# Reordering early loads and buffer hand-overs in an encoder block on eight cores

## What was changed

x's last part is issued behind chunk 10 in the queue's order of the program (chunks 11 and 12 now stand behind it). ScalarE and VectorE split chunk 4 ahead of x's part 2, and chunk 5 ahead of part 3. The ring may use the memory of `kv_high[0]` and `kv_x[0]` (two buffers, one of them new to the ring: `LEFT_GATE_SLOT`) and one high-part buffer as soon as 7 chunks are used, where it waited for 8. Chunk 11 goes to the buffer `X_SLOT`. The GLU's bias rows are loaded at chunk 12 in place of 16, the gates' at chunks 27 and 38 in place of 10 and 43, and GpSimd spreads the gates' first row after the GLU's.

```diff
-XT_LOAD_AFTER = {1: 1, 7: 2, 12: 3}
+XT_LOAD_AFTER = {1: 1, 7: 2, 10: 3}
-KV_AT = (None, 1, 3, 4)
+KV_AT = (None, 1, 4, 5)
...
-BGLU_LOAD_AT = 16
+BGLU_LOAD_AT = 12
-GATE_LOAD_AT = (10, 43)
+GATE_LOAD_AT = (27, 38)
@@ def plan_slots():
-            + [(-1, 14), (-1, 15)]
+            + [(-1, 14), (-1, BGLU_LOAD_AT - 1)]
...
-            + [(V_END - 1, 41)]
+            + [(V_END - 2, GATE_LOAD_AT[1] - 2)]
...
-            + [(V_END - 1, N_CHUNKS)] * N_HIGH
+            + [(V_END - 2, N_CHUNKS), (V_END - 1, N_CHUNKS)]
             + [(V_END - 1, V_END - 1)]
-            + [(V_END - 2, TURN_C_AT[0] - 1)])
+            + [(V_END - 3, TURN_C_AT[0] - 1)]
+            + [(V_END - 2, GATE_LOAD_AT[0] - 2)])
+LEFT_GATE_SLOT = SQUARES_SLOT + 1
@@ def plan_ring():
+        if c == BGLU_LOAD_AT - 1:
+            slot = X_SLOT
@@ SyncE, load(c, src)
-                elif KV_SLOT <= s < KT_SLOT:
+                elif s in (GATE_SLOT, LEFT_GATE_SLOT, HIGH_SLOT):
+                    sp.wait_ge(chunk_used, V_END - 1)
+                elif KV_SLOT <= s < GATE_SLOT:
                     sp.wait_ge(chunk_used, V_END)
@@ GpSimd
-            pool.wait_ge(bgate_loaded, 16)
-            pool.partition_broadcast(gates[0][0:LOC, :], ...).then_inc(bgate_spread, 1)
...
-            pool.wait_ge(bgate_loaded, 16 * 2)
-            pool.partition_broadcast(gates[1][0:LOC, :], ...).then_inc(bgate_spread, 1)
+            for w in range(2):
+                pool.wait_ge(bgate_loaded, 16 * (w + 1))
+                pool.partition_broadcast(gates[w][0:LOC, :], ...).then_inc(bgate_spread, 1)
@@ ScalarE, at the chunks of GATE_LOAD_AT
-                    act.wait_ge(chunk_used, C_OF["v", 0, 2] + 1)
-                    if w == 1:
-                        act.wait_ge(chunk_used, GATE_FREE)
+                    act.wait_ge(chunk_used, (LEFT_GATE_FREE, GATE_FREE)[w])
```

More of the change, by code:

```diff
@@ L305 @@
 GATE_FREE = max(c for c in range(MIX_C) if RING_SLOT[c] == GATE_SLOT) + 1
+LEFT_GATE_FREE = max(c for c in range(MIX_C) if RING_SLOT[c] == LEFT_GATE_SLOT) + 1
 X_FREE = max(c for c in range(MIX_C) if RING_SLOT[c] == X_SLOT) + 1
@@ L357, in build @@
                    + [r_kv_slot, r_kv_slot + 8 * KB, r_gates[1]] + [r_kt, r_v, r_att, r_k]
-                   + [r_high + s * CHUNK * 4 for s in range(N_HIGH)] + [r_v, r_cn])
+                   + [r_high + s * CHUNK * 4 for s in range(N_HIGH)] + [r_v, r_cn, r_gates[0]])
         w_raw = [at(f"w_raw{s}", [CHUNK], F32, o) for s, o in enumerate(slot_at)]
@@ L734, in _ @@
                 root(k_rstd[:, heads], k_ms[:, heads]).then_inc(k_rstd_ready, 1)
-            pool.wait_ge(bgate_loaded, 16)
-            pool.partition_broadcast(gates[0][0:LOC, :], gates[0][0:1, :], channels=LOC).then_inc(bgate_spread, 1)
             pool.wait_ge(q_ms_ready, 1)
@@ L743, in _ @@
                                      channels=LOC).then_inc(bglu_spread, 1)
-            pool.wait_ge(bgate_loaded, 16 * 2)
-            pool.partition_broadcast(gates[1][0:LOC, :], gates[1][0:1, :], channels=LOC).then_inc(bgate_spread, 1)
+            for w in range(2):
+                pool.wait_ge(bgate_loaded, 16 * (w + 1))
+                pool.partition_broadcast(gates[w][0:LOC, :], gates[w][0:1, :],
+                                         channels=LOC).then_inc(bgate_spread, 1)
             pool.wait_ge(var_copied, 1)
```

## What the kernel has to compute

```python
h = rmsnorm(x, norm_mix_g)                        # x: 512 x 2048, float32
z = h @ w_in + b_in                               # w_in: 2048 x 8192
q, k, v, cv, gates = split(z, [1024, 1536, 2048, 4096])
a = attention(rope(norm(q)), rope(norm(k)), v) @ w_attn_o    # 8 query, 4 key heads
u, ug = split(cv)
c = silu(layernorm(depthwise_conv31(u * sigmoid(ug)))) @ w_conv_o
g_a, g_c = split(sigmoid(gates))
x = x + (g_a * a + g_c * c) @ w_out
h2 = rmsnorm(x, norm_ffn_g)
gt, val = split(h2 @ w_ffn_up)                    # 2048 x 11264
x = x + (silu(depthwise_conv3(gt)) * val) @ w_ffn_down
y = rmsnorm(x, norm_final_g)
```

## Baseline

| what | value |
|---|---|
| time, median of 3 runs | 768.37 us (766.97 to 769.3) |
| the profiled execution's own time | 775.98 us |
| its span, slowest core (core 7) | 773.7 us; the 8 cores 757.7 to 773.7 |
| TensorE busy | 712.3 us (92%) |
| VectorE, ScalarE, GpSimd busy | 191.4, 156.6, 33.9 us |
| DMA moved | 246.48 MB, mean 319 GB/s over the span |
| chain that ended last | PE 54%, DMA 28%, issue 14% |

### Its profile

The page is one execution under the profiler, slowest core; times in us unless marked ns, Lnnn a source line. Parts: engine busy times, 40 slices in busy tenths (PEclk is TensorE's granted clock), DMA queues, the critical chain, the costliest instruction groups (busy, mean ns, idle before and its releaser), DMA issues.

```text
span 773.7 us, 9870 instructions; the slowest of 8 cores (757.7 to 773.7 us)
## 1 busy us (share of the span) xinstructions
PE 712.3 (92%) x4256; PEld 299.1 (39%) x4256; DVE 191.4 (25%) x372; ACT 156.6 (20%) x337; POOL 33.9 (4%) x35
## 2 busy tenths in 40 slices
PE   4996999989999999999999997888787899999996
PEld 3875873323333322222334342333232333332353
DVE  4654250236974212312111011010101010101011
ACT  5534161234520153212111001010101010101001
POOL 0310221010010000000000000000000000100000
PEclk9998999999999999999999999999999988888887
DMA  9999639999999999999999999999999999999993
GB/s 264 281 339 332 218 113 302 339 337 339 345 336 341 341 338 327 338 334 332 338 343 330 336 338 339 339 335 335 340 339 338 337 332 341 341 342 335 340 327 100
DMA packets 36189, 246.48 MB, mean 319 GB/s; under 512 B 4258, under 2 KB 5612, under 8 KB 6765
## 3 DMA queue, kind: packets, MB, share of 16 engines
q1 hardware_dynamic: 35008, 244.34, 93.8%
q10 hardware_dynamic: 1138, 1.51, 0.9%
HBM read 245.31 MB, written 0.52 MB: 318 GB/s over the span
## 4 chain that ended last, share of the span: by engine, by line
PE 54%; DMA 28%; issue 14%; DVE 2%; POOL 1%; ACT 1%; SPq 0%; POOLq 0%; DVEq 0%; ACTq 0%
PE bank L1426 27%; DMA w_raw<-w_up_dram 22%; PE bank L1437 8%; PE bank L1461 4%; PE bank L1462 3%; PE bank L1463 3%; DMA g_fin<-g_final_dram 3%; PE bank L1446 3%; PE bank L1683 2%; DMA kv_x<-xt_all_dram 2%; PE bank L1481 1%; DMA w_raw<-w_in_dram 1%; PE bank L1510 1%; PE bank L1529 1%; DVE kv_low L1124 0%
## 5 line engine op out<-in xcount | busy, mean ns | idle before, releaser
L1437 PE MATMUL bank<-w_raw,h_plain 128*66 128x512 f32 x352 | 167.1, 635 | 9.7 <-DMA w_raw<-w_up_dram 9.7
L1426 PE MATMUL bank<-w_raw,loc_xg 128*32 128x512 f32 (+1 forms) x1344 | 149.7, 599 | 2.7 <-DVE glu L1144 2.7
L1683 PE MATMUL bank<-w_raw,f_u 128*64 128x256 f32 x704 | 91.5, 410 | 20.4 <-DMA w_raw<-w_down_dram 20.4
L1437 PEld LDWEIGHTS bank<-w_raw,h_plain 128*66 128x66 f32 x352 | 50.2, 146 | 119.9 <-issue 118.2
L1446 PE MATMUL bank<-w_raw,h_plain 128*64 128x512 f32 x352 | 87.5, 638 | 3.6 <-DMA w_raw<-w_up_dram 3.5
L1426 PEld LDWEIGHTS bank<-w_raw,loc_xg 128*32 128x32 f32 (+1 forms) x1344 | 39.7, 104 | 98.5 <-issue 93.9
L1683 PEld LDWEIGHTS bank<-w_raw,f_u 128*64 128x64 f32 x704 | 51.7, 145 | 59.6 <-DMA w_raw<-w_down_dram 20.6
L1461 PE MATMUL bank<-w_high,kv_high 128*128 128x512 f32 x128 | 52.8, 412 | 18.4 <-DVE w_low L1117 10.0
L1365 DVE TENSOR_SCALAR f_sum<-f_near,par 128x64 f32<-128x64 f32 x44 | 10.8, 310 | 232.3 <-ACT f_near L1051 232.3
L1041 ACT ACTIVATE f_gate<-bank,gate_scale 66x512 f32<-66x512 f32 x11 | 7.5, 682 | 244.6 <-PE bank L1437 244.6
L1463 PE MATMUL bank<-w_high,kv_low 128*128 128x512 f32 x128 | 52.0, 406 | 0.0
(11 more groups left out here) (167 smaller groups left out, 459.3 us busy)
## 6 DMA issues: line engine op xcount, KB each, us to landing
w_raw<-w_up_dram SPq DMA_DIRECT2D x88, 1024.0 KB, 34.4
w_raw<-w_in_dram SPq DMA_DIRECT2D x63, 1024.0 KB, 17.8
w_raw<-w_down_dram SPq DMA_DIRECT2D x43, 1024.0 KB, 34.1
w_raw<-w_out_dram SPq DMA_DIRECT2D x16, 1024.0 KB, 32.4
w_raw<-w_attn_o_dram SPq DMA_DIRECT2D x8, 1024.0 KB, 22.5
w_raw<-w_conv_o_dram SPq DMA_DIRECT2D x8, 1024.0 KB, 24.0
kv_x<-xt_all_dram SPq DMA_DIRECT2D x3, 1024.0 KB, 15.3
kv_x<-xt_all_dram SPq DMA_DIRECT2D x2, 512.0 KB, 7.4
```

What stands on the lines that cost most here:

```text
L1426: ins = pe.matmul(bank[2 * home + g % 2][rows, :], tokens[:, k0 + kk, QUARTER * third:QUARTER * third + n], w_raw[RING_SLOT[c]][:, block_c ...
L1437: ins = pe.matmul(ps, tokens[:, k0 + kk, :], w_raw[RING_SLOT[c]][:, block_cols(kk)], start=first and kk == 0, stop=last and kk == KQ - 1)
L1683: ins = pe.matmul(bank[n][OWN * s:OWN * s + OWN, 0:SIDE_W], own[:, kk, :], w_raw[RING_SLOT[c]][:, a:a + SIDE_W], start=False, stop=last an ...
```

## Measured

New time over old: 0.9884, so faster.

The changed kernel takes 759.44 us (median of 4 runs, 757.98 to 759.95) against 768.05 us for the kernel before on the same chip. The ratio is 0.9884, 95% interval 0.9863 to 0.9906: 8.6 us faster, about half of the 18 us forecast and 0.4 us above the range.

A forecast was written before the change was run, and what follows sets the result against it. The DMA was taken to bound the late kernel, so its early gain moves the end: 16 to 18 us from the pause, up to 2 us just behind it, summed as 768.4 - 18 = 750.4 us; predicted 750.5, range 744 to 759 us.

The forecast's parts named there:

- Late in the kernel the DMA sets the pace: From 500 to 600 us: the DMA moves 338 GB/s without a pause while TensorE is busy 82 of 100 us.
- The key and value chunks did end sooner: Before chunk 8: x's last part lands about 6 us sooner, both splits are done before; TensorE reaches chunk 8 11.5 us earlier.
- TensorE's 8.4 us of waits on chunk splits: Key and value chunks: splits stand behind x's tiles on ScalarE, the longer wait, 5.9 us, behind a late part of x.
- its clock there: TensorE's granted clock from 57 to 80 us, 0.79 before, should stay up, worth about 3 us.
- The hole from 80 to 116 us: DMA idle there, about 20 us lost; 2 to 4 us of pause expected to remain, a gain of 16 to 18 us.
- the loss that was called small: At 150 to 200 us: DMA gains about 5 us more than TensorE, so loads in flight, 12.8 us deep, get shallower.
- about 4 MB through the buffers opened at chunk 7: Last 11 us of the key and value stage: three buffers open at chunk 7, so about 4 MB can flow.
- the rows would come in time: Bias rows, at their moved load places, arrive before they are needed; no time was counted for them.
- The squares' buffer: In the key and value stage: this buffer was said to be asked for by chunk 20.
- The rival: Gate chunks and attention: ring runs dry, ScalarE blocks at chunks 27 and 38, TensorE stalls 20 us and more; 772 us, chance 0.03.
- Its first half: Through the gate chunks: the ring, with two buffers given back to the bias rows sooner, runs dry.

## Review

### Why the direction was right and the size twice too large

The change was forecast to save 18 us (750.5 us, range 744 to 759) and saved 8.6 us (759.44 us).

**What held.** Late in the kernel the DMA sets the pace. From 500 to 600 us it moves 338 GB/s before and 341 after without a pause, with TensorE busy for 81 to 82 of 100 us, so what counts is how far the DMA is when that stage begins. The key and value chunks did end sooner. x's last part lands 7.0 us after its issue on core 2, where it took 10.6 us (on core 7 5.1 us, where it took 12.3). TensorE's 8.4 us of waits on chunk splits (core 7) are gone, its clock there holds 1.00 from 57 to 80 us where it was 0.79, and chunk 8 starts 10.4 us sooner in the mean of the cores (forecast 11.5). The hole from 80 to 116 us closed: 343 GB/s in the mean of the cores where it was 170, and 301 with x's move and the reordered splits alone. By 160 us the DMA was 5.2 MB ahead, 15.4 us at 338 GB/s, against 16 to 18 us forecast.

**What failed: the loss that was called small.** The forecast saw that the DMA would gain more than TensorE and that the loads in flight, 12.8 us deep on core 7, would get shallower, and it put this into the sum as nothing. It cost about 5 us. Of the 18 us forecast, 15.4 us were there at 160 us, 10.7 us at 230 us and 8.6 us at the end. While TensorE works on chunks 26 to 36, every load of chunks 43 to 53 waits for the chunk 17 places earlier, before and after the change. The DMA cannot be further ahead than these buffers allow: from 150 to 200 us SyncE waited on core 2 for nothing but chunks to be used. The loads there became 6.5 us deep (before 8.9), the queue ran dry for moments and the rate from 160 to 230 us fell to 297 GB/s (before 323). Over the 8 cores the lead shrank from 5.2 to 3.6 MB, that is to 10.7 us. That is about TensorE's own lead: behind the first GLU group core 2 goes on at 153.4 us where it went on at 164.3 us.

**The main cause of the measured gain is that TensorE finishes the keys and values some 10 us sooner.** With x's move and the reordered splits alone the kernel took 0.9869 of the time before, the whole gain. With the earlier buffers and the moved bias rows alone it took 0.9995, although by 160 us it had moved 3.0 MB more than before: at 230 us it stood at 68.1 MB against 68.2. The forecast counted on about 4 MB through the buffers opened at chunk 7. The 3.0 MB, some 9 us of DMA, were real bytes, and they were worth nothing at the end. Further runs point the same way. A TensorE stall of up to 6.1 us just ahead of the tight stretch, the wait for the GLU's bias row, taken away, brought the ratio from 0.9884 (0.989 measured again) to 0.9835. One buffer fewer in it brought 0.9918 against 0.989 on the same chip, with intervals that touch.

**A second miss that cost nothing.** The forecast named one pause of the DMA and did not ask what the queue holds while x's last part waits for its buffer. Chunks 11 and 12 were what filled it. With both behind x's part the DMA on core 2 fell to 92 GB/s from 50 to 57 us (315 before), and in the mean of the cores to 270 GB/s from 50 to 80 us (331 before), 1.8 MB or 5.4 us that the forecast did not have. With x's last part put back behind chunk 12 this hole was gone (336 GB/s on core 2 from 50 to 57 us), and yet the kernel was slower, 0.9938 of the time before, as chunk 8 started 2.8 us later; by 160 us the DMA had moved as much with the hole as without it (50.2 and 50.1 MB). Ahead of the stretch limited by buffers, this pause of the DMA was free and a delay of TensorE was not.

**A third miss: the bias rows.** The forecast said that the rows would come in time. The GLU's row is asked for at 113 us on core 2, but TensorE waited 5.3 us for it, as before (5.7 us). GpSimd spreads it only behind q's root (the power operation on q's mean squares), and sits idle for 13.5 us between the two. As the kernel before had the same wait, it took nothing from the 8.6 us; with the row spread first the gain would have been some 4 us larger.

**A misread detail.** The squares' buffer is asked for by chunk 21 and not by chunk 20, by the plan of buffers. No run shows an effect of it.

**The rival** in the forecast, that blocked bias loads would make the kernel slower (772 us), did not come about. Its first half, a ring that runs dry, did, while the GLU's and the first gate chunks are used, but not through buffers given back to the bias rows: the distance in that stretch is 17 before and after. From 116 to 250 us TensorE waited on core 2 for nothing but the GLU's row, so the stalls that would have given back 20 us are not there.

**What stays open.** That the tight stretch caps the gain is shown by what the parts brought alone, and no run made that stretch wider. The lead of 10.7 us at 230 us stands against 8.6 us measured, and it comes from one trace of each kernel; the run with the earlier buffers alone, whose time is that of before, stands at 230 us where before stood. The slowest core sets the time: by core the changed kernel has spans from 745.9 to 757.9 us, and the four with waits of 4.8 to 6.1 us for the GLU's row are the slowest four. No run separated this remainder from the scatter between executions.

### What to carry to other kernels

In a streaming kernel with two limits in turn, compute with few buffers first and the DMA later, follow the distance between the chunk being loaded and the chunk being used through the whole run. Here a gain of the DMA survived only up to the stretch where that distance was at its cap, and there the compute engine's lead was what was passed on. So price an earlier load at the tightest stretch behind it and not at the hole that it fills, and count the stalls of the compute engine ahead of that stretch, even where the engine has slack later: a wait of up to 6.1 us taken away there was worth some 4 us.

### What the runs showed of the hardware that was not expected

GpSimd needs 9.5 to 14.3 us to go from the power operation (`q_rstd`) to the partition broadcast of the GLU's row, with nothing in the profile between them although in the changed kernel the row had been asked for 21 us before the root began; this is so on all 8 cores, before and after. With the spread put first, the row had landed and its spread began at 117.55 us on core 2. The way back, from the broadcast to the root, cannot be read: the root started at 133.23 us, when its operand came, and a gap of this size would be hidden in the 13.4 us before it. The Trainium skill, "GPSIMD Engine Reference", section "2.1 Instruction dispatch", says that the first call to a freshly loaded kernel pays for a load of its code, about 6 us, with no visible instruction. The trace has a gap without an instruction as well, but of 9.5 us at least, and not at the first broadcast: that of `b_qk` had run at 54.20 us on core 2. Whether code is loaded again here was not tested.

TensorE's clock fell behind its wait for the row. On core 2 TensorE was idle for 5.35 us up to 153.4 us, and the granted clock was 0.50 from 153.4 to 156 us (1.2 in place of 2.4 GHz) and 1.00 again from 158 us on; over 135 to 160 us that is 0.86. With the row spread first it was 1.00 from 116 to 160 us. In the changed kernel the cores with waits of 1.4 to 2.5 us for the row ended at 745.9 to 750.4 us, and those with 4.8 to 6.1 us at 754.5 to 757.9 us. That is a coincidence in one trace and not a cause shown: with the row spread first no core waited for it, and the eight cores, which do the same work, still ended between 751.2 and 759.3 us.
